# Adding two tiles of squares on GpSimd before the column sums on TensorE

**Profile.** How to read it: one execution, slowest core, us unless ns; L and a number is a source line. 1 busy time by engine, 2 the same in 40 slices (tenths; PEclk the granted TensorE clock), 3 DMA queues, 4 the chain that set the end, 5 groups by cost and what they waited for, 6 DMA issues and landing times.

```text
span 1328.3 us, 17676 instructions
## 1 busy us (share of the span) xinstructions
PE 1256.7 (95%) x6277; PEld 1028.4 (77%) x6277; DVE 841.5 (63%) x1196; ACT 596.5 (45%) x909; POOL 57.5 (4%) x50
## 2 busy tenths in 40 slices
PE   7899999999989999999998799868999999999997
PEld 5688888888877887777776689866888888888885
DVE  5987778877754356666667668997655422455322
ACT  6456656675543255555555452534332211222112
POOL 0011110011100000000000000121000000000000
PEclk9999999999989999999999799979999999999999
DMA  5333233332314332222221132121323333333332
GB/s 165 104 103 106 77 112 110 95 111 79 95 48 119 94 95 80 64 64 70 72 63 48 48 94 78 51 60 52 94 82 94 95 94 94 95 95 95 111 95 79
DMA packets 203289, 115.57 MB, mean 87 GB/s; under 512 B 3456, under 2 KB 201216, under 8 KB 202224
## 3 DMA queue, kind: packets, MB, share of 16 engines
q1 hardware_dynamic: 201472, 104.50, 27.5%
q0 software_dynamic: 1776, 10.53, 2.2%
HBM read 112.85 MB, written 2.16 MB: 87 GB/s over the span
## 4 chain that ended last, share of the span: by engine, by line
PE 78%; DVE 13%; ACT 5%; issue 4%; DMA 1%; DVEq 0%; ACTq 0%; SPq 0%
PE psum L500 69%; DVE arena L1780 2%; DVE arena L1631 2%; ACT w_hi L915 2%; DVE w_lo L1340 1%; PE psum L689 1%; PE psum L578 1%; PE psum L594 1%; PE psum L586 1%; PE psum L569 1%; ACT arena L1112 1%; ACT L1112 1%; DVE stat L1635 1%; DVE arena L1643 1%; PE psum L560 0%
## 5 line engine op out<-in xcount | busy, mean ns | idle before, releaser
L915 ACT ACTIVATE w_hi<-w_raw 128x1024 fp32r<-128x1024 f32 x191 | 202.1, 1058 | 509.6 <-PE psum L500 509.4
L500 PE MATMUL psum<-a_hi,w_hi 128*128 128x512 f32 (+1 forms) x1000 | 359.9, 378 | 4.2 <-DVE w_lo L1340 4.2
L500 PE MATMUL psum<-a_lo,w_hi 128*128 128x512 f32 (+1 forms) x1000 | 354.2, 373 | 0.0
L500 PE MATMUL psum<-a_hi,w_lo 128*128 128x512 f32 (+1 forms) x1000 | 352.1, 370 | 0.0
L1340 DVE TENSOR_TENSOR w_lo<-w_raw,w_hi 128x1024 fp32r<-128x1024 f32 x191 | 234.3, 1227 | 158.4 <-ACT w_hi L915 158.1
L500 PE MATMUL psum<-b_hi,w_hi 128*128 128x512 f32 x640 | 256.5, 401 | 8.7 <-DVE b_lo L1519 4.1
L500 PE MATMUL psum<-b_lo,w_hi 128*128 128x512 f32 x640 | 255.3, 399 | 0.0
L500 PE MATMUL psum<-b_hi,w_lo 128*128 128x512 f32 x640 | 253.6, 396 | 0.0
L500 PEld LDWEIGHTS psum<-a_hi,w_hi 128*128 128x128 f32 x1000 | 182.6, 190 | 41.7 <-issue 7.2
L500 PEld LDWEIGHTS psum<-a_hi,w_lo 128*128 128x128 f32 x1000 | 181.9, 190 | 33.6
L500 PEld LDWEIGHTS psum<-a_lo,w_hi 128*128 128x128 f32 x1000 | 181.9, 190 | 31.7
(11 more groups left out here) (265 smaller groups left out, 1249.6 us busy)
## 6 DMA issues: line engine op xcount, KB each, us to landing
w_raw<-a_w_in SPq DMA_DIRECT2D x49, 512.0 KB, 3.8
w_raw<-w_up SPq DMA_DIRECT2D x32, 512.0 KB, 3.9
w_raw<-w_down SPq DMA_DIRECT2D x32, 512.0 KB, 3.7
arena<-acs POOLq DMA_DIRECT2D x8, 1024.0 KB, 4.9
w_raw<-a_w_out SPq DMA_DIRECT2D x16, 512.0 KB, 3.7
w_raw<-w_kv SPq DMA_DIRECT2D x16, 512.0 KB, 3.7
w_raw<-b_w_in SPq DMA_DIRECT2D x16, 512.0 KB, 3.7
w_raw<-w_in SPq DMA_DIRECT2D x14, 512.0 KB, 3.6
```

What stands on the lines that cost most here:

```text
L500: ins = mm(out, wv[:, u.par, k, :], xv[:, k0 + k, c0:c0 + cn], start=(first and begin and i == 0 and n == 0), stop=(last and end and i == ...
L915: ac(w_hi[:, u.par, :, :], w_raw[:, u.par, :, :], ACT.Copy).then_inc(S["hi_ready"], 1)
```

**Starting point.**

- median of 3 runs: 1331.65 us (1330.3 to 1333.02)
- the profiled execution: 1330.3 us, span 1328.3 us
- granted TensorE clock, mean: 0.977
- TensorE (PE) busy: 1256.7 us, 95%
- VectorE (DVE) busy: 841.5 us, 63%
- ScalarE (ACT) busy: 596.5 us, 45%
- GpSimd (POOL) busy: 57.5 us, 4%

**Task.**

```python
SSM_D_INNER, SSM_GROUPS = 2048, 8

def gated_group_rms_norm(y, z, g):
    u = y.astype(jnp.float32) * jax.nn.silu(z.astype(jnp.float32))
    shp = u.shape
    u = u.reshape(shp[:-1] + (SSM_GROUPS, SSM_D_INNER // SSM_GROUPS))
    u = u * lax.rsqrt(jnp.mean(u * u, axis=-1, keepdims=True) + EPS)
    return u.reshape(shp) * g.astype(jnp.float32)

def mamba2_layer(x, ...):
    ...
    y = ssd_chunked_scan(xs * dt[..., None], a * dt, bm, cm)
    y = y + d_skip.astype(jnp.float32).reshape(G, R, 1) * xs
    y = gated_group_rms_norm(y.reshape(b, s, SSM_D_INNER), z, gate_norm_g).astype(x.dtype)
    return x + y @ w_out
```

**Modification.** GpSimd adds the two tiles of squares in place (`add_squares`), under a new semaphore `gadd_ready`. TensorE then sums one tile with the helper `sums`, 4 matmuls instead of 8. GpSimd waits for the sums (`gst_ready`) and no longer for the reciprocal (`grs_ready`) before it overwrites the memory of `gsq`. The spread of the reciprocal is set after 4 of the 8 depth steps of the sixth tile instead of after 6.

```diff
--- before.py
+++ after.py
@@ -294,7 +294,7 @@
             "dt_pre dt_exp dt_acs dt_endexp dt_tok dt_tp tok_ready gt_ready tap_ready "
 
             "pre_silu silu_done mexp_ready dec_ready e_ready tpx_ready cb_ready bt_ready xw_ready m_ready "
-            "st_ready s_ready y_ready u_ready gsq_ready gst_ready gsd_ready grs_ready grb_ready un_ready uh_ready "
+            "st_ready s_ready y_ready u_ready gsq_ready gadd_ready gst_ready gsd_ready grs_ready grb_ready un_ready uh_ready "
             "ul_ready "
 
             "sq_ready ss_ready nst_ready ah_ready al_ready nsd_ready nrs_ready nrb_ready nrt_ready bh_ready bl_ready "
@@ -423,6 +423,12 @@
                 nc.gpsimd.tensor_tensor(mix, decay_in, gacs.rearrange("p (c h) -> p h c", h=HPG).unsqueeze(3)
                                         .to_broadcast([P, HPG, NT, P]), ALU.subtract).then_inc(S["seg_ready"], 1)
 
+            def add_squares(s):
+
+                pool.wait_ge(S["gsq_ready"], (s + 1).v)
+                nc.gpsimd.tensor_tensor(gsq[:, 0, :], gsq[:, 0, :], gsq[:, 1, :], ALU.add
+                                        ).then_inc(S["gadd_ready"], 1)
+
             spread(Lin(0))
             pool.wait_ge(S["tok_ready"], 1)
             exponents(Lin(0))
@@ -430,8 +436,10 @@
                 pool.wait_ge(S["e_ready"], i * HPG)
                 pool.wait_ge(S["seg_ready"], i)
                 spread(Lin(0, 1, i))
-                pool.wait_ge(S["grs_ready"], i)
+                add_squares(Lin(-1, 1, i))
+                pool.wait_ge(S["gst_ready"], i)
                 exponents(Lin(0, 1, i))
+            add_squares(Lin(GROUPS - 1))
             pool.wait_ge(S["ul_ready"], GROUPS)
             pool.dma_start(lamt, t["b_lambda"].rearrange("l a b -> (l a b)").partition_broadcast(P)
                            ).then_inc(S["lam_in"], 16)
@@ -588,12 +596,8 @@
                 ins.then_inc(S["y_ready"], 1)
 
             def group_sums(s):
-                pe.wait_ge(S["gsq_ready"], (s + 1).v)
-                for i, (c0, cn) in enumerate(TOKENS1):
-                    for j in range(2):
-                        ins = mm(bank(6)[0:cn, i:i + 1], gsq[:, j, c0:c0 + cn], one, start=(j == 0), stop=(j == 1),
-                                 skip_group_check=True)
-                ins.then_inc(S["gst_ready"], 1)
+                pe.wait_ge(S["gadd_ready"], (s + 1).v)
+                sums(bank(6), gsq[:, 0, :], TOKENS1, S["gst_ready"])
 
             def group_spread(s):
 
@@ -612,9 +616,9 @@
                 tile_of(u + 3, m + 3, a_hi, a_lo, False)
                 tile_of(u + 4, m + 4, a_hi, a_lo, False)
                 group_sums(s)
-                tile_of(u + 5, m + 5, a_hi, a_lo, False, ks=range(6))
+                tile_of(u + 5, m + 5, a_hi, a_lo, False, ks=range(4))
                 group_spread(s)
-                tile_of(u + 5, m + 5, a_hi, a_lo, False, ks=range(6, KT))
+                tile_of(u + 5, m + 5, a_hi, a_lo, False, ks=range(4, KT))
 
             for j in range(1, 6):
                 tile_of(Lin(U_MAMBA + j), Lin(M_MAMBA + j), a_hi, a_lo, False)
```

**Outcome.** Change in run time: +0.89%.

The kernel became slower: 1342.88 us (1340.67 to 1344.46) against 1332.34 us before (1330.3 to 1334.12), a ratio of 1.0089 with a 95% interval of 1.0074 to 1.0104, or 12 us (10 to 14). The medians are of four executions each; the ratio is taken over all on record, 21 of the kernel after (mean 1344.15 us), so it is not the quotient of the medians.

A forecast was written before the change was run, and what follows sets the result against it. TensorE was taken to bound the groups. Saving 0.97 us less a 0.78 us wait nets 0.19 us in seven groups: 1331.65 - 1.3 - 0.2 (last group), about 1330.1 us, range 1326.5 to 1334.0.

The forecast's parts named there:

- TensorE sets the time in the groups: In a middle group TensorE is busy for all of 42 us, VectorE for 33.8 and ScalarE for 26.5.
- The halved sums: Column sums on TensorE: sixteen passes take 1.94 us, eight should take 0.97, saving 0.97 us in each group.
- The addition on GpSimd: GpSimd's added 512-column addition: estimated 0.95 us, hidden in seven groups between the squares' end (223.88) and the sums' start (226.22).
- The reciprocal ends at the same time after the sums start: VectorE's reciprocal waits only for the root, behind silus and table load, not the sums; it stays near 230.6 us.
- The earlier spread: On TensorE, the spread's weight load could come at 229.82 us, the reciprocal only near 230.6: a new wait of about 0.78 us.
- The last group: Halved sums give 1.5 us, the addition takes 1.05, the slow stretch behind may end later: near 0, 0.2 us in the sum.
- The strongest way to a slower kernel: The new 0.8 us wait drops TensorE's clock, costing 1.8 us per group, about 1342 us; slower by over 0.2% had 0.15.

**Why the prediction was wrong.**

It forecast 1330.1 us, no measurable difference; the kernel took 1342.88 us, 0.9% more, and outside the range of 1326.5 to 1334.0.

The main cause is the one line of the change that the prediction priced at nothing: GpSimd no longer waits for the reciprocal, but only for the sums, before it starts its 3.65 us subtraction for the next group. It then starts 0.38 us ahead of VectorE's subtraction for `w_lo`, the low part of the next tile's weights, which takes 4.34 us instead of 1.22 us, and the reciprocal stands behind it. TensorE is held up for 2.9 us in each of seven groups. With that one wait put back in the changed kernel, it took 1329.31 us against 1331.42 us before. It does harm only together with the rest of the change: moved alone, in the kernel before, it changed nothing (1331.82 against 1331.18 us), as the subtraction there starts 0.15 us behind the end of `w_lo`.

Step by step:

- *TensorE sets the time in the groups, so what leaves its queue is gained unless it becomes a wait.* Right. With the addition and the shorter sums alone the kernel took 1327.17 us against 1331.42 us (ratio over all executions 0.9950), and the step of a group fell by 0.89 us.
- *The halved sums save 0.97 us in each group.* Right in kind, a little less in size: from their start to the next tile's first matmul they took 1.04 us against 1.94, which saves 0.90 us.
- *The addition on GpSimd takes 0.95 us and is hidden.* Hidden it is in seven groups, but it takes 1.26 us alone (in the last group) and 1.70 us where it starts during VectorE's `w_lo` (232.08 to 233.30, the addition 232.75 to 234.45). In turn the VectorE instruction behind `w_lo`, a tap of the convolution with both tensor inputs in SBUF, takes 1.61 instead of 0.75 us. By that the reciprocal comes 0.3 us later: with the addition and the shorter sums alone it ended 4.65 us after the sums started, and 4.32 us before.
- *The reciprocal ends at the same time after the sums start, as it hangs on ScalarE's silus, table load and root.* This is the step that failed. The root did end nearly on time (4.43 us after the start of the sums, against 4.11 us before), but the prediction asked only what the reciprocal waits for by semaphore and not what stands ahead of it in VectorE's queue. There stood `w_lo`, and the moved GpSimd work met it. The reciprocal ended 6.54 us after the sums started and not 4.32. With all of the change kept and only the order of those two instructions on VectorE turned round, the kernel took 1329.91 us (ratio to before 0.9992).
- *The earlier spread makes a wait of 0.78 us.* Right in kind, and mis-sized even without the collision: with GpSimd's wait put back, the spread's weight loads came 4.70 us after the sums started where 3.67 was free, 1.0 us: the forecast's 0.8, plus the 0.3 us of the tap, less the 0.07 us by which the sums save less. The early place of the spread costs 0.88 us a group there (42.47 against 41.59 us), which eats the gain of the sums, and 1.32 us a group with the collision (44.33 against 43.01). So both moves together turn a gain of 0.5% into a loss of 0.9%, and the moved GpSimd wait is the larger: with it put back the ratio to before falls from 1.0089 to 0.9982, with the spread put back to 1.0031.
- *The last group comes to about nothing (0.2 us of gain in the sum).* Nearly, in these traces: from the end of the squares to the spread 9.08 us before (386.06 to 395.14) and 9.46 us after (403.00 to 412.46), a loss of 0.4 us. The halving gave 1.7 us (3.09 to 1.38 from the start of the sums to the next matmul), the addition took 1.3 of it, and the slow stretch behind was 0.75 us longer. But that stretch varies by the moment at which the clock falls: with GpSimd's wait alone moved, which leaves the last group as it was, it took 7.44 us (387.09 to 394.53), the sums 2.06 us and not 3.23. Measured by that, the loss is 2.0 us. This term stays open.
- *The strongest way to a slower kernel: the new wait lowers TensorE's clock in every group, 1342 us.* The time came out as that rival had it, but for another reason; the number was met by chance. The wait was 2.9 us and not 0.8, and still the granted clock was 1.00 around it in six of seven groups. In one (its step from 234.99 to 280.63 us is 45.64 us, 1.3 us over the others) the matmuls behind the wait started 0.42 to 0.58 us apart instead of 0.23 for 1.9 us; 0.43 us is their step at the lower level of 1.2 GHz, and the clock from 240 to 246 us is 0.72. That is a tenth of the loss. Over the whole profiled execution the clock was 0.976, against 0.977 before.

The Trainium skill states the rule that was missed: the page "SBUF — State Buffer", section "Who interferes with whom", says that "A DVE instruction with two SBUF inputs contends with a GpSimd instruction that reads SBUF", and that the one which starts first keeps the other fully out. The rows agree: `w_lo` (both inputs in SBUF) ended 1.07 us after GpSimd did, where it takes 1.22 us alone; and with GpSimd's wait alone moved, a GpSimd copy of 16 columns that began under `w_lo` took 0.47 us instead of 0.19 and ended 0.06 us behind it. The same page says that a VectorE instruction with at most one SBUF input, outside its two-port modes, does not contend; this agrees too, with 1.22 us for the product with the spread reciprocal (one input in PSUM) and 0.18 us for the reciprocal, each wholly under GpSimd's subtraction: the product with GpSimd's wait put back (230.55 to 231.77, GpSimd 230.34 to 233.99), the reciprocal where it was set ahead of `w_lo` (230.30 to 230.48, GpSimd 227.56 to 231.21).

**What to carry to other kernels.**

When a change moves an instruction of GpSimd in time, lay its new interval over VectorE's timeline and look for instructions with both inputs in SBUF; then ask what stands behind them in VectorE's queue. A semaphore that looks stronger than the data needs may be what keeps two engines apart, so relax it only after that look. And price each line of a change by its own row, even if it only moves a wait.

**What the runs showed of the hardware.**

- A VectorE instruction with both inputs in SBUF and a GpSimd one that reads SBUF excluded each other almost wholly: the 1024-column subtraction went from 1.22 to 4.34 us under a GpSimd subtraction that started 0.38 us ahead, and the 512-column GpSimd addition from 1.26 to 1.70 us behind a VectorE subtraction that was already running for 0.67 us. In the second case the VectorE subtraction kept its 1.22 us: the first to start was not slowed.
- GpSimd's addition of two 512-column tiles took 1.26 us and its 2048-column subtraction 3.65 us, so the short one costs over a third more than a quarter of the long one (0.91 us).
- A wait of 2.9 us in each step of 44 us left TensorE's granted clock at 1.00 in six of seven groups; in one the matmuls behind it were at the lower level for 1.9 us, which cost 1.3 us.
